# Six staged rows, later adaLN turns, and output-projection splits moved into the sample stage of a decoder layer

## The edit

The staged rows grow from four to six (the scratch of the squares moves to a place that the indexer's keys leave free, and ScalarE waits once for their store). The adaLN turns go from behind units 0 and 1 of a projection to behind units 3 and 4. In the sample stage the tensors are laid out anew; its constants are loaded ahead of the first window; the high parts of the first two thirds of `oT` are copied by ScalarE between its copies of keys and the low parts subtracted by GpSimd in place; the first two blocks of output weights are loaded and split there too, behind the scores. `back` then splits only the last third, and loads the first gate and down weights in another order.

```diff
@@ front
+    ROWS = 6
-    ubuf = T.at("ubuf", [P, 4, WCH], F32, UB)
-    usq = T.at("usq", [P, 4, WCH], BF16, T.end)
+    ubuf = T.at("ubuf", [P, ROWS, WCH], F32, UB)
+    usq = T.at("usq", [P, 4, WCH], BF16, LB + 26624)
+    MOD_TURN_AT = 3
...
-                    if t < len(turns):
-                        ada_turn(turns[t])
+                    if 0 <= t - MOD_TURN_AT < len(turns):
+                        ada_turn(turns[t - MOD_TURN_AT])
...
-                    if u - NIDX >= 4:
-                        act.wait_ge(unit_st[u % 4], 16 * nst[u - 4])
-                    last = act.activation(ubuf[:, u % 4, :], src[:, 0:256], ACT.Copy)
+                    if u - NIDX >= ROWS:
+                        act.wait_ge(unit_st[u % ROWS], 16 * nst[u - ROWS])
+                    last = act.activation(ubuf[:, u % ROWS, :], src[:, 0:256], ACT.Copy)
...
+            act.wait_ge(ik_out, 32)
...
-                        if turns:
+                        if turns and t >= MOD_TURN_AT:
                             ada_bias(turns.pop(0))
@@ sample_attention
+    ahi = T.at("ahi", [P, KD, TOK], F32R, PERS_END + 4 * KD * TOK)
+    olo = T.at("olo", [P, KD, TOK], F32R, PERS_END)
...
         @block.sync
-            load_window(0)
             for dst, src in ((expand[:], A["expand"]), (mask[:, 0:2, :], A["mask_as"]), (pick[:], A["pick"]),
                              (headsel[:], A["headsel"])):
                 sp.dma_start(dst, src).then_inc(ldc, 16)
-            for n in range(1, NSEQ):
+            for n in range(NSEQ):
                 load_window(n)
...
+            sp.wait_ge(sc, 2)
+            for d in range(2):
+                sp.dma_start(ow[:, d], A["w_out"][0, :, d * P:(d + 1) * P].rearrange("(k p) n -> p k n", p=P)
+                             ).then_inc(ow_in[d], 16)
         @block.gpsimd
+            for th in range(2):
+                for k in range(KD):
+                    pool.wait_ge(o_hi, KD * th + k + 1)
+                    pool.tensor_tensor(olo[:, k, third(th)], oT[:, k, third(th)], ahi[:, k, third(th)].bitcast(F32),
+                                       ALU.subtract).then_inc(o_lo, 1)
+            for d in range(2):
+                pool.wait_ge(ow_hi, d + 1)
+                pool.tensor_tensor(owl[:, d], ow[:, d], owh[:, d].bitcast(F32), ALU.subtract).then_inc(ow_lo, 1)
         @block.scalar
+                for k in (2 * (n % 4), 2 * (n % 4) + 1):
+                    act.activation(ahi[:, k, third(n // 4)], oT[:, k, third(n // 4)], ACT.Copy).then_inc(o_hi, 1)
...
+            for d in range(2):
+                act.wait_ge(ow_in[d], 16)
+                act.activation(owh[:, d], ow[:, d], ACT.Copy).then_inc(ow_hi, 1)
@@ back
-            load_out(0)
-            load_out(1)
...
-            sp.wait_ge(o_hi, 3 * KD)
-            sp.wait_ge(o_lo, 3 * KD)
             load_gate_up(0, 0)
-            load_down(0, 0)
-            load_down(1, 1)
             for d in range(4, KD):
                 load_out(d)
             sp.wait_ge(op_mm, 3 * KD)
             load_gate_up(1, 1)
+            load_down(0, 0)
+            load_down(1, 1)
...
-            for th in range(3):
-                for k in range(KD):
-                    act.activation(ahi[:, k, third(th)], oT[:, k, third(th)], ACT.Copy).then_inc(o_hi, 1)
-                if th == 0:
-                    split_out(0)
-                    split_out(1)
+            for k in range(KD):
+                act.activation(ahi[:, k, third(2)], oT[:, k, third(2)], ACT.Copy).then_inc(o_hi, 1)
...
-            for th in range(3):
-                for k in range(KD):
-                    v.wait_ge(o_hi, KD * th + k + 1)
-                    v.tensor_tensor(alo[:, k, third(th)], oT[:, k, third(th)], ahi[:, k, third(th)].bitcast(F32),
-                                    ALU.subtract).then_inc(o_lo, 1)
+            for k in range(KD):
+                v.wait_ge(o_hi, KD * 2 + k + 1)
+                v.tensor_tensor(olo[:, k, third(2)], oT[:, k, third(2)], ahi[:, k, third(2)].bitcast(F32),
+                                ALU.subtract).then_inc(o_lo, 1)
```

More of the change, by code:

```diff
@@ L61 @@
 XB = 25344
+OW = PERS_END + 16 * KD * TOK + 24 * P * KD
 def constants():
@@ L215, in front @@
     cand = T.at("cand", [P, 7], U32, T.end)
-    ss = T.at("ss", [P, 4, 4], F32, T.end)
-    sd = T.at("sd", [P, 4, 4], F32, T.end)
-    rs = T.at("rs", [P, 4, 4], F32, T.end)
+    ss = T.at("ss", [P, ROWS, 4], F32, T.end)
+    sd = T.at("sd", [P, ROWS, 4], F32, T.end)
+    rs = T.at("rs", [P, ROWS, 4], F32, T.end)
     iw = T.at("iw", [P, NTILE + 1, 8], F32, T.end)
@@ L265, in front @@
     sco = T.at("sco", [P, sum(width)], F32, T.end)
+    usq = T.at("usq", [P, 4, WCH], BF16, LB + 26624)
+    assert T.end <= LB + 28928
     relu = T.at("relu", [P, 2, 1024], F32, WB)
@@ L389, in front @@
     nst = [0] * len(units)
-    tot = [0] * 4
+    tot = [0] * ROWS
     for u in range(NIDX, len(units)):
-        tot[u % 4] += len(stores(u))
-        nst[u] = tot[u % 4]
+        tot[u % ROWS] += len(stores(u))
+        nst[u] = tot[u % ROWS]
     st_total = list(tot)
@@ L431, in front @@
     unit_rope = sem("unit_rope")
-    unit_st = [sem(f"unit_st{r}") for r in range(4)]
+    unit_st = [sem(f"unit_st{r}") for r in range(ROWS)]
     ik_split = sem("ik_split")
@@ L516, in store @@
                         n = s[3]
-                        src = ubuf[n * TSEQ:(n + 1) * TSEQ, u % 4, s[1]:s[2]]
+                        src = ubuf[n * TSEQ:(n + 1) * TSEQ, u % ROWS, s[1]:s[2]]
                     else:
-                        src = ubuf[0:rows, u % 4, s[1]:s[2]]
-                    sp.dma_start(s[0], src).then_inc(unit_st[u % 4], 16)
+                        src = ubuf[0:rows, u % ROWS, s[1]:s[2]]
+                    sp.dma_start(s[0], src).then_inc(unit_st[u % ROWS], 16)
             load(0)
@@ L832, in root @@
                     act.wait_ge(unit_read, u + 1)
-                    act.activation(sd[:, u % 4, 0:heads(u)], ss[:, u % 4, 0:heads(u)], ACT.Sqrt,
+                    act.activation(sd[:, u % ROWS, 0:heads(u)], ss[:, u % ROWS, 0:heads(u)], ACT.Sqrt,
                                    scale=1.0 / HD, bias=EPS).then_inc(sd_ready, 1)
@@ L856, in unit @@
                             last = act.activation(usq[:, u % 4, cols], src[:, cols], ACT.Square,
-                                                  accum_out=ss[:, u % 4, h:h + 1])
+                                                  accum_out=ss[:, u % ROWS, h:h + 1])
                     last.then_inc(unit_read, 1)
@@ L954, in load_first_head @@
             def load_first_head():
-                for r in range(4):
-                    act.wait_ge(unit_st[r], 16 * max(nst[u] for u in range(NIDX, NIDX + 3 * (NTILE + 1)) if u % 4 == r))
+                for r in range(ROWS):
+                    act.wait_ge(unit_st[r], 16 * max(nst[u] for u in range(NIDX, NIDX + 3 * (NTILE + 1)) if u % ROWS == r))
                 act.wait_ge(whi_done, len(proj))
@@ L1063, in rotate @@
                 else:
-                    x = ubuf[:, u % 4, 0:64 * nh].rearrange("p (h d) -> p h d", d=HD)
+                    x = ubuf[:, u % ROWS, 0:64 * nh].rearrange("p (h d) -> p h d", d=HD)
                 if normed(u):
@@ L1438, in scale @@
                     v.wait_ge(sd_ready, norm_before[u] + 1)
-                    v.reciprocal(rs[:, u % 4, 0:nh], sd[:, u % 4, 0:nh]).then_inc(rs_done, 1)
+                    v.reciprocal(rs[:, u % ROWS, 0:nh], sd[:, u % ROWS, 0:nh]).then_inc(rs_done, 1)
                     v.wait_ge(rs_done, norm_before[u] + 1)
-                    x = ubuf[:, u % 4, 0:nh * HD].rearrange("p (h d) -> p h d", d=HD)
-                    v.tensor_tensor(x, x, rs[:, u % 4, 0:nh].unsqueeze(2).to_broadcast([P, nh, HD]),
+                    x = ubuf[:, u % ROWS, 0:nh * HD].rearrange("p (h d) -> p h d", d=HD)
+                    v.tensor_tensor(x, x, rs[:, u % ROWS, 0:nh].unsqueeze(2).to_broadcast([P, nh, HD]),
                                     ALU.mult).then_inc(unit_norm, 1)
@@ L1641, in _ @@
                 if p == 1:
-                    for r in range(4):
+                    for r in range(len(S["unit_st"])):
                         sp.wait_ge(S["unit_st"][r], 16 * S["st_total"][r])
@@ L1977, in sample_attention @@
     qs, knew, vnew, kpg, pages, ld, kv_pg = [S[x] for x in ("qs", "knew", "vnew", "kpg", "pages", "ld", "kv_pg")]
-    qa = T.at("qa_blk", [P, 4, NSEQ, 8, TSEQ], F32, PERS_END + 4 * KD * TOK)
+    ahi = T.at("ahi", [P, KD, TOK], F32R, PERS_END + 4 * KD * TOK)
+    olo = T.at("olo", [P, KD, TOK], F32R, PERS_END)
+    qa = T.at("qa_blk", [P, 4, NSEQ, 8, TSEQ], F32, PERS_END + 8 * KD * TOK)
     qb = T.at("qb_blk", [P, NSEQ, 8, TSEQ], F32, T.end)
-    kw = T.at("kw", [P, 3, KT, 512], F32, T.end)
     vw = T.at("vw", [P, NSEQ, KT, 512], F32, T.end)
     vpg = T.at("vpg", [P, NSEQ, KT, P], F32, T.end)
-    kTa = T.at("kTa", [P, 4, 4, NEWW], F32, T.end)
-    kTb = T.at("kTb", [P, 4, NEWW], F32, T.end)
```

(27 more changed lines are left out.)

## The program it belongs to

```python
mod = jax.nn.silu(c) @ w_ada + b_ada                 # 6 x 1024 columns
xn = rms_norm(x, norm1_g) * (1 + sc1) + sh1
qa, ka, va, qb, kb, vb, iq, ik, iw = split_proj(xn @ w_in)   # 2888 columns
# qa, ka, qb, kb: RMSNorm per head of 64, rotary on a quarter; iq, ik: rotary
oa = dilated attention of 8 heads (three window patterns, merged)
ob = attention of 8 heads over the top-k keys that the indexer (iq, ik, iw) picks
o = jnp.concatenate([oa, ob], axis=-1)
x = x + g1 * (o @ w_out)
xn = rms_norm(x, norm2_g) * (1 + sc2) + sh2
gate, up = jnp.split(xn @ w_gate_up, 2, axis=-1)
y = x + g2 * ((jax.nn.silu(gate) * up) @ w_down)
```

## The kernel as it stood

| | before |
|---|---|
| time, median of 3 runs (us) | 1792.56 (1792.12 to 1794.27) |
| the profiled execution's time / span (us) | 1792.48 / 1790.9 |
| TensorE matmul busy | 1612.7 us, 90% |
| VectorE / ScalarE / GpSimd busy | 48% / 38% / 33% |
| mean granted TensorE clock | 0.954 |
| later projections, end of TensorE's part (us from the start) | 521.6 |
| first matmul of the output projection (us from the start) | 888.82 |

### Profiler output for the unedited kernel

How to read it: one execution, slowest core, us unless ns; L and a number is a source line. 1 busy time by engine, 2 the same in 40 slices (tenths; PEclk the granted TensorE clock), 3 DMA queues, 4 the chain that set the end, 5 groups by cost and what they waited for, 6 DMA issues and landing times.

```text
span 1790.9 us, 29669 instructions
## 1 busy us (share of the span) xinstructions
PE 1612.7 (90%) x10750; PEld 1515.3 (85%) x10750; DVE 868.3 (48%) x1995; ACT 684.2 (38%) x1780; POOL 587.3 (33%) x741
## 2 busy tenths in 40 slices
PE   5696898999888888886699699999999999999998
PEld 3594688888877777775499599999999999999998
DVE  1904977877778888885521731321312313303214
ACT  4414647667437778773322511111121121121111
POOL 2344155646423433212124233232232132232220
PEclk7798999999989999998799899999999999999999
DMA  7700033443342221103530221121011111111002
GB/s 253 260 25 6 25 99 102 129 152 102 111 144 70 86 69 58 38 8 115 218 115 13 66 75 48 36 59 47 23 51 43 47 47 47 47 47 35 12 1 98
DMA packets 138045, 135.30 MB, mean 76 GB/s; under 512 B 7229, under 2 KB 126957, under 8 KB 137302
## 3 DMA queue, kind: packets, MB, share of 16 engines
q1 hardware_dynamic: 111190, 106.43, 18.8%
q10 hardware_dynamic: 25104, 24.64, 4.3%
q0 software_dynamic: 1648, 2.89, 0.5%
HBM read 115.29 MB, written 27.04 MB: 79 GB/s over the span
## 4 chain that ended last, share of the span: by engine, by line
PE 48%; DVE 2%; DMA 1%; ACT 1%; POOL 0%; issue 0%; DVEq 0%; SPq 0%
PE bank L2408 28%; PE wide L2424 14%; PE bank L2387 5%; DVE xn L2647 0%; DVE alo L2657 0%; DMA out_y_p<-yn 0%; DVE rstd L2631 0%; DMA ow<-in_w_out 0%; ACT ahi L2524 0%; POOL owl L2555 0%; DVE yn L2701 0%; ACT gwh L2482 0%; PE wide L2369 0%; PE bank L2448 0%; ACT L2496 0%; ACT L2514 0%
## 5 line engine op out<-in xcount | busy, mean ns | idle before, releaser
L2668 DVE TENSOR_TENSOR hf<-bank,sg 128x352 f32<-128x352 f32 x66 | 34.7, 525 | 463.7 <-PE bank L2408 454.5
L2569 POOL TENSOR_TENSOR hlo<-hf,hhi 128x352 fp32r<-128x352 f32 x66 | 62.7, 949 | 503.9 <-ACT hhi L2498 503.9
L2408 PE MATMUL bank<-ahi,gwh 128*128 128x352 f32 x1056 | 196.3, 328 | 11.5 <-DVE hf L2668 6.6
L2681 DVE SCALAR_TENSOR_TENSOR x<-wide,modT,x 128x352 f32<-128x352 f32 (+1 forms) x264 | 151.2, 573 | 97.0 <-PE wide L2424 97.0
L2408 PE MATMUL bank<-alo,gwh 128*128 128x352 f32 x1056 | 192.1, 324 | 2.3 <-DVE alo L2657 2.3
L2408 PE MATMUL bank<-ahi,gwl 128*128 128x352 f32 x1056 | 193.2, 325 | 0.0
L2408 PEld LDWEIGHTS bank<-ahi,gwh 128*128 128x128 f32 x1056 | 176.3, 190 | 14.3 <-DVE hf L2668 6.9
L2408 PEld LDWEIGHTS bank<-alo,gwh 128*128 128x128 f32 x1056 | 174.2, 189 | 2.9 <-DVE alo L2657 2.9
L2408 PEld LDWEIGHTS bank<-ahi,gwl 128*128 128x128 f32 x1056 | 175.9, 190 | 0.0
L2424 PE MATMUL wide<-hlo,dwh 128*128 128x352 f32 x528 | 171.3, 325 | 0.0
L2424 PE MATMUL wide<-hhi,dwl 128*128 128x352 f32 x528 | 170.4, 323 | 0.0
(11 more groups left out here) (349 smaller groups left out, 3449.1 us busy)
## 6 DMA issues: line engine op xcount, KB each, us to landing
gw<-in_w_gate_up SPq DMA_DIRECT2D x44, 512.0 KB, 5.0
raw<-in_w_ada ACTq DMA_DIRECT2D x14, 1024.0 KB, 6.3
dw<-in_w_down SPq DMA_DIRECT2D x22, 512.0 KB, 3.6
raw<-in_w_ada SPq DMA_DIRECT2D x10, 1024.0 KB, 7.5
raw<-in_w_in ACTq DMA_DIRECT2D x8, 1024.0 KB, 5.4
scr_x<-xT SPq DMA_DIRECT2D x1, 4224.0 KB, 18.6
xnat<-in_x_prompt SPq DMA_DIRECT2D x8, 512.0 KB, 5.8
scr_q<-ubuf SPq DMA_DIRECT2D x32, 128.0 KB, 1.8
```

The source lines that it names most:

```text
L2408: mm = pe.matmul(pb[2 * s + side][:, 0:THIRD], a[r][:, k, side, :], b[:, k, third(th)], start=(p == 0 and k == 0), stop=(p == 2 and k == K ...
L2569: pool.tensor_tensor(hlo[:, r, third(th)], hf[:, (3 * r + th) % 2, :], hhi[:, r, third(th)].bitcast(F32), ALU.subtract).then_inc(h_lo, 1)
L2668: v.tensor_tensor(hf[:, s, :], pb[2 * s + 1][:, 0:THIRD], sg[:, s, :], ALU.mult).then_inc(h_mul, 1)
L2681: ins = v.scalar_tensor_tensor(out=x1[:, d, cols], in0=src[:, 0:n], scalar=modT[:, 40 + d, 0:1], in1=x1[:, d, cols], op0=ALU.mult, op1=ALU ...
```

## Measured

Faster: a run takes 2.6% less time than it did.

The changed kernel takes 1746.67 us (1745.74 to 1750.82), against 1793.41 us for the kernel before beside it: a ratio of 0.9744, 95% interval 0.9726 to 0.9762. In a second comparison it took 1748.83 us against 1793.40 us, 0.9752 (0.9736 to 0.9768). The span of the profiled execution went from 1790.9 to 1744.2 us.

The account below looks back on a forecast made before the run. The prediction took TensorE's path to bound the kernel, VectorE's search being the next limit in the later projections. Its terms 23 + 7.5 + 1, about 31 us, gave 1762 us, range 1746 to 1780 us.

Parts of the forecast that it names:

- The gain in the projections: Later projections: TensorE's waits for ScalarE at the adaLN turns and slow matmuls behind them shrink, 23 us gained.
- at most 33 us at stake: Later projections: six TensorE waits, 21.0 us in all, plus some 12 us of slower matmuls behind them.
- the next limit: Later projections: VectorE's top-k search limits next, idling only 28.1 us for square roots and 18.3 us for tallies.
- The rival: VectorE's search keeps its length, added subtractions and copies slow the sample stage's key placing; about 1798 us, slower 0.05.
- Asking for the turn three units later gives TensorE about 8.6 us more: Later projections: with later adaLN turns and six rows (some 5.8 us), both cover the longest wait, 5.59 us.
- share the queues with 1 MB weight loads: Later projections: ScalarE is late as it waits for stores from four staged rows, sharing queues with weight loads.
- 7.5 us at the end of the sample stage: Before the output projection: of 8.45 us for weights and splits only the block boundary stays, 7.5 us gained.
- ScalarE's and GpSimd's added splits fit in their idle time: Sample stage: the splits added to ScalarE and GpSimd fit in those engines' idle time.
- the constants: Sample stage: constants ahead of the first window load give perhaps 1 us; window and value loads still bound it.

Follow-up runs that it names:

- the sample part alone: Sample stage and output projection as changed, projections as in the kernel before; against the kernel before: 1788.80 us, ratio 0.9981.

## Review

### Why the prediction fell short though its main mechanism held

The forecast was 1762 us (1746 to 1780), 31 us faster; measured were 1746.67 us, 46.7 us faster, at the lower edge of the range. The main cause of the measured time is the depth of the staged rows, the buffers in which units of a projection are normed, rotated and stored: with six in place of four ScalarE no longer waits for stores (44.5 us before, 0.2 after), TensorE runs the later projections almost without a gap (0.8 us idle), and that stage shrinks from 302.8 to 263.1 us. With six rows and the turns left where they were the kernel took 1748.65 us, as fast as with both; with the later turns but four rows, 1773.96 us.

- **The gain in the projections was sized at 23 us; it was 39.7 us.** This is the step that failed, and two terms of it were wrong. The forecast put at most 33 us at stake: 21.0 us of waits in front of the adaLN turns (small transposing matmuls) and, as an estimate, 12 us of slow matmuls behind them. Measured were 23.8 us of idle time, since a seventh wait of 3.5 us lay ahead of the stretch that had been read, and 15.9 us for the slow clock. Then 10 us were taken off because VectorE, which runs the top-k search, is the next limit, and its waits for ScalarE, 28.1 us for square roots and 18.3 us for tallies, should "shrink too, but not vanish". They shrank from 57.7 to 15.4 us over the whole stage, since both are waits for ScalarE, which was late for the same reason. VectorE's own work there was 237.5 us before and 239.4 us after, some 24 us less than the 263.1 us that TensorE then took. So the limit was not reached: the search ends with TensorE's last piece in both kernels (483.62 and 483.70 us after, 522.08 and 521.60 before). The rival, a search that keeps its length, with a sample stage slowed by the splits and about 1798 us for the kernel, did not come. With four rows and later turns, where ScalarE was still late, the search ended 6.5 us after TensorE.
- **"Asking for the turn three units later gives TensorE about 8.6 us more" and covers the longest wait.** It held for the wait at the turn, but not for the time. With four rows the turns' waits vanished and ScalarE's lateness reached TensorE at ordinary units, as far as the traces show through the PSUM places: 14.1 us idle, 283.0 us for the stage. With six rows the move is worth nothing that the runs show.
- **ScalarE is late because its stores "share the queues with 1 MB weight loads".** Only in part, and not the queues: the profile has ScalarE's loads on one queue and SyncE's stores on another, and what they share is the 16 DMA engines. One row, that of the longest wait, was followed from its filling to its reuse: 17.7 us, 5.4 of them the store; the rest was the deferred square root, VectorE's search and GpSimd's half weight split. Four rows at 2.88 us per unit give 11.5 us, six 17.3. With a store of the median 1.8 us the row would have taken 14.1 us (an estimate from these numbers), still more than four rows give.
- **7.5 us at the end of the sample stage.** Right: 8.45 us of idle time became 0.92.
- **"ScalarE's and GpSimd's added splits fit in their idle time".** They fit on their own engines, and yet held up another: VectorE's scaling of the probabilities took 3.63 us beside GpSimd's subtractions in place of 0.37, and TensorE's wait there grew by 3.3 us. With half of the subtractions put behind the scaling it took 0.37 us again. That the stage's stretch shrank by 8.4 us in the whole kernel, close to the 7.5 and 1 us of the forecast, is partly luck: the constants brought 2.5 us in place of 1 (5.86 us of waiting became 3.39), smaller differences some 1.7 us, and the new wait took 3.3 us back. With the sample part alone the kernel gained 3.9 us and the stretch 5.6 us: the wait for the scaling was 6.15 us there against 5.07 in the whole kernel, and the stretch's matmuls took 39.7 us against 37.5. Why the slow clock lasts longer in some of these traces stays open.

### What to carry to other kernels

Size a ring of staged buffers by the time from filling one to its reuse, followed through every engine and the store, over the pace at which they are filled: here 17.7 us, for the row with the longest wait, over 2.88 us, where four were too few and six enough. Before taking a busy engine as the next limit, ask what its idle time waits for; if that is the engine about to be freed, the wait goes with it. Moving a consumer later hides a late producer only until the next shared buffer runs out.

### What the runs showed of the hardware

VectorE's scaling of a 128 x 288 float32 tile from SBUF to SBUF took 3.63, 4.70, 4.41, 2.88 and 3.53 us in five traces where GpSimd subtracted beside it, and 0.37 us in the three where it did not; each long one ended 0.16 to 0.18 us after GpSimd's run of back-to-back subtractions. The Trainium skill states in "SBUF — State Buffer", section "Who interferes with whom", that a VectorE `tensor_scalar` in a two-port mode and a GpSimd instruction use one pair of ports, and that the one that issues later is fully blocked (no row shows in which mode this one ran). The traces agree that it is held up, but not for one instruction of 0.92 us: for three to five of them, up to the end of the run. VectorE's copies of keys out of PSUM beside the same subtractions kept their 0.69 us.

In the later projections the granted clock stood at 1.00 and the stage took 263.10 to 263.13 us in the five traces with six rows, where TensorE idled under 1 us; in the kernel before the gaps cost 23.8 us themselves and 15.9 us more in matmuls at a lower clock.

A 128 KB store that SyncE issued 2.0 us behind a 1 MB load of ScalarE's took 5.4 us until ScalarE went on, against a median of 1.8 us, and its queue moved no byte while the load's moved its first 0.90 MB.
